# Norms by token tile, first chunks with the tokens stationary, in a two-block transformer kernel

## What was changed

Each norm now runs by token tile: the first tile's rows are turned ahead of the last product of the stage before, and the second tile's after the first tile has gone through both first chunks. ScalarE and VectorE each bring half of the 128-column blocks, scaled, from PSUM to SBUF (`row_part`, `row_parts`); ScalarE rounds four blocks to the high part and VectorE forms the low part. An FFN's first two chunks are now the two halves of the contraction, each with 256 columns of both weights, and go through `rows_pass` with 128 tokens stationary and 512 weight columns moving. Their result is copied to SBUF by ScalarE and transposed back to columns (`first_turn`). The mixer's first chunk becomes `fv`, by tokens. At norm 3 ScalarE handles the first tile's sigmoids and root before the second tile's sigmoids.

```diff
-IN2_COLS = [("fq", 0), ("fk", 512), ("misc", 1), ("misc", 0), ("fq", 256), ("fk", 768), ("fv", 1024), ("iq", 2184),
+IN2_COLS = [("fv", 1024), ("fq", 0), ("fk", 512), ("misc", 1), ("misc", 0), ("fq", 256), ("fk", 768), ("iq", 2184),
     ("fv", 1280), ("dq", 1544), ("dq", 1800), ("ga", 2480), ("ga", 2736), ("ga", 2992), ("ga", 3248),
     ("gb", 3504), ("gb", 3760), ("gb", 4016), ("gb", 4272)]
 FOX = 8
...
-FIRST = [(psX, 2, 3), (psX, 2, 3), (psA, 0, 1)]
+H_BANK = {1: psA, 2: psX, 3: psA, 4: psX, 5: psX}
...
-    def row_hi(m, gain, shift):
-
-        for k in range(KT):
-            act.wait_ge(sem("h_turned"), 4 * (m - 1) + k // 2 + 1)
-            a_.activation(hh[:, k, :], h_of[m][:, k, :], ACT.Identity, bias=shift(k), scale=gain(k)).then_inc(sem("hhi_ready"), 1)
+    def row_part(m, t, k, gain, shift):
+
+        act.wait_ge(sem("h_turned"), 2 * (m - 1) + t + 1)
+        a_.activation(nb2[:, k, tile_of(t)], h_of(m, k, t), ACT.Identity, bias=shift(k), scale=gain(k)).then_inc(sem("part_act"), 1)
+
+    def row_hi(m, t, c):
+
+        act.wait_ge(sem("part_act"), 2 * h_at(m, t, c) + 2)
+        act.wait_ge(sem("part_dve"), 2 * h_at(m, t, c) + 2)
+        a_.copy(hh[:, 4 * c:4 * c + 4, tile_of(t)], nb2[:, 4 * c:4 * c + 4, tile_of(t)]).then_inc(sem("hhi_ready"), 1)
+
+    def rows_hi(m, t, gain, shift):
+
+        if m > 2:
+            act.wait_ge(sem("gains_set"), 1 if m == 3 else 3)
+        for c in range(2):
+            for k in (4 * c, 4 * c + 2):
+                row_part(m, t, k, gain, shift)
+            row_hi(m, t, c)
...
     row_root(1, 0)
+    hi(OUT1 + 5)
+    rows_hi(1, 0, lambda k: colA("norm_ffn", k), lambda k: zero)
     row_square(1, 1, 0)
-    hi(OUT1 + 5)
     row_square(1, 1, 1)
     row_root(1, 1)
-    row_hi(1, lambda k: colA("norm_ffn", k), lambda k: zero)
+    rows_hi(1, 1, lambda k: colA("norm_ffn", k), lambda k: zero)
 
...
-    hi(PGATE + 4)
     act.wait_ge(sem("row_root"), 4)
+    a_.preload_act_table_set("sigmoid_and_others")
 
     def gate_sig(n):
 
...
         act.wait_ge(*((sem("pg_rows"), n + 1) if n < 2 else (sem("wt_used"), PGATE + n + 1)))
         if n >= 2:
             act.wait_ge(sem("x_ready"), X_PGATE + n - 1)
-        a_.activation(f_s[:, n % 2, :], psX[:, 2 * c + t, :], ACT.Sigmoid, scale=st(rs_at + t)).then_inc(sem("pg_sig"), 1)
-
-    for n in range(3):
+            act.wait_ge(sem("gain_square"), n - 1)
+        a_.activation(f_s[:, n % 2, :], psX[:, n, :], ACT.Sigmoid, scale=st(rs_at + t)).then_inc(sem("pg_sig"), 1)
+
+    for n in range(2):
         gate_sig(n)
-        if n:
-            row_square(3, 0, n - 1)
-            gain_square(0, n - 1)
-    hi(PGATE + 5)
-    gate_sig(3)
+    hi(PGATE + 4)
     a_.preload_act_table_set("natural_log_exp_and_others")
-    row_square(3, 1, 0)
-    gain_square(1, 0)
+    for n in range(2):
+        row_square(3, 0, n)
+        gain_square(0, n)
     gain_bias(0)
     gain_root(0)
-    row_square(3, 1, 1)
+    a_.preload_act_table_set("sigmoid_and_others")
+    for n in range(2, 4):
+        gate_sig(n)
+    a_.preload_act_table_set("natural_log_exp_and_others")
+    hi(PGATE + 5)
+    rows_hi(3, 0, lambda k: gain2[:, k:k + 1], lambda k: modT[:, k:k + 1])
+    for n in range(2):
+        row_square(3, 1, n)
+        gain_square(1, n)
     gain_bias(1)
-    gain_square(1, 1)
     gain_root(1)
-    row_hi(3, lambda k: gain2[:, k:k + 1], lambda k: modT[:, k:k + 1])
+    rows_hi(3, 1, lambda k: gain2[:, k:k + 1], lambda k: modT[:, k:k + 1])
...
-    def row_lo(m, gain, shift=None):
-
-        def scaled(k):
-            dve.wait_ge(sem("hhi_ready"), KT * (m - 1) + k + 2 - k % 2)
+    def row_parts(m, t, gain, shift=None):
+
+        dve.wait_ge(sem("h_turned"), 2 * (m - 1) + t + 1)
+        for k in range(1, KT, 2):
+            dst, src = nb2[:, k, tile_of(t)], h_of(m, k, t)
             if shift is None:
-                v_.scalar_tensor_tensor(hl[:, k, :], h_of[m][:, k, :], gain(k), hh[:, k, :].bitcast(F32),
-                                        ALU.mult, ALU.subtract).then_inc(sem("hlo_ready"), 1)
+                v_.tensor_scalar(dst, src, gain(k), None, ALU.mult).then_inc(sem("part_dve"), 1)
             else:
-                v_.scalar_tensor_tensor((nb2 if m == 3 else nb)[:, k, :], h_of[m][:, k, :], gain(k), hh[:, k, :].bitcast(F32),
-                                        ALU.mult, ALU.subtract).then_inc(sem("h_rest"), 1)
-
-        def shifted(k):
-            dve.wait_ge(sem("h_rest"), KT * (m - 3) + k + 1)
-            v_.tensor_scalar(hl[:, k, :], (nb2 if m == 3 else nb)[:, k, :], shift(k), None, ALU.add).then_inc(sem("hlo_ready"), 1)
-
-        for k in range(KT):
-            scaled(k)
-            if shift and k:
-                shifted(k - 1)
-        if shift:
-            shifted(KT - 1)
+                v_.tensor_scalar(dst, src, gain(k), shift(k), ALU.mult, ALU.add).then_inc(sem("part_dve"), 1)
+
+    def row_lo(m, t, c):
+
+        dve.wait_ge(sem("part_dve"), 2 * h_at(m, t, c) + 2)
+        dve.wait_ge(sem("hhi_ready"), h_at(m, t, c) + 1)
+        v_.tensor_tensor(hl[:, 4 * c:4 * c + 4, tile_of(t)], nb2[:, 4 * c:4 * c + 4, tile_of(t)],
+                         hh[:, 4 * c:4 * c + 4, tile_of(t)].bitcast(F32), ALU.subtract).then_inc(sem("hlo_ready"), 1)
...
     lo(OUT1 + 3)
-    x_update(X_OUT1, 0, psX[:, 0, :], (sem("out1_rows"), 1))
+    x_update(X_OUT1, 0, psX[:, 0, :], (sem("out_rows"), 1))
     lo(OUT1 + 4)
-    x_update(X_OUT1, 1, psX[:, 2, :], (sem("out1_rows"), 2))
+    x_update(X_OUT1, 1, psX[:, 2, :], (sem("out_rows"), 2))
+    row_scale(1, 0)
     x_update(X_OUT1, 2, psX[:, 1, :], (sem("wt_used"), OUT1 + 3))
-    row_scale(1, 0)
+    row_parts(1, 0, lambda k: colA("norm_ffn", k))
+    row_lo(1, 0, 0)
     x_update(X_OUT1, 3, psX[:, 3, :], (sem("wt_used"), OUT1 + 4))
+    row_lo(1, 0, 1)
+    lo(OUT1 + 5)
     row_scale(1, 1)
-    lo(OUT1 + 5)
-    row_lo(1, lambda k: colA("norm_ffn", k))
+    row_parts(1, 1, lambda k: colA("norm_ffn", k))
+    row_lo(1, 1, 0)
+    row_lo(1, 1, 1)
...
             if n == 2 and f == 1:
-                modulation(3, psX[:, 0, :], 24, 64)
+                row_scale(4, 0)
+                modulation(3, psX[:, 3, :], 24, 64)
                 gains(1)
                 gains(2)
+            if n == 3 and f < 2:
+                row_parts(m, 0, gain, shift)
+                row_lo(m, 0, 0)
...
+    row_lo(2, 0, 1)
     lo(PLE + 1)
-    row_lo(2, lambda k: colA("norm_ple", k))
+    row_parts(2, 1, lambda k: colA("norm_ple", k))
+    row_lo(2, 1, 0)
+    row_lo(2, 1, 1)
     lo(PLE + 2)
...
+        if n == 1:
+            lo(PGATE + 4)
+            row_scale(3, 0)
+        if n == 2:
+            row_parts(3, 0, lambda k: gain2[:, k:k + 1], lambda k: modT[:, k:k + 1])
+    row_lo(3, 0, 0)
+    row_lo(3, 0, 1)
+    lo(PGATE + 5)
     row_scale(3, 1)
-    lo(PGATE + 5)
-    row_lo(3, lambda k: gain2[:, k:k + 1], lambda k: modT[:, k:k + 1])
+    row_parts(3, 1, lambda k: gain2[:, k:k + 1], lambda k: modT[:, k:k + 1])
+    row_lo(3, 1, 0)
+    row_lo(3, 1, 1)
...
-    def gemm_pair(b, banks, m):
-
+    def rows_pass(b, bank, half, t, m):
+
+        have_hi(b)
+        pe.wait_ge(sem("hhi_ready"), h_at(m, t, half) + 1)
+        pe.wait_ge(sem("hlo_ready"), h_at(m, t, half) + 1)
+        wh, wl = (kview(x[b % 3], 4) for x in (whi, wlo))
+        for k in range(4):
+            kk = 4 * half + k
+            pe.matmul(bank, hh[:, kk, tile_of(t)], wh[:, k, :], start=(kk == 0), stop=False, skip_group_check=True)
+            pe.matmul(bank, hl[:, kk, tile_of(t)], wh[:, k, :], start=False, stop=False, skip_group_check=True)
         have(b)
-        wh, wl = (kview(x[b % 3], KT) for x in (whi, wlo))
-        for k in range(KT):
-            pe.wait_ge(sem("hhi_ready"), KT * (m - 1) + k + 1)
-            for t in range(2):
-                dst = banks[0][:, 256 * t:256 * t + 256]
-                pe.matmul(dst, wh[:, k, P * t:P * t + P], hh[:, k, :], start=(k == 0 and t == 0), stop=False, skip_group_check=True)
-                pe.matmul(dst, wl[:, k, P * t:P * t + P], hh[:, k, :], start=False, stop=False, skip_group_check=True)
-        for part, buf in enumerate((whi, wlo)):
-            if part:
-                have(b + 1)
-            else:
-                have_hi(b + 1)
-            w = kview(buf[(b + 1) % 3], KT)
-            for t in range(2):
-                for k in range(KT):
-                    pe.matmul(banks[1][:, 256 * t:256 * t + 256], w[:, k, P * t:P * t + P], hh[:, k, :],
-                              start=(part == 0 and k == 0 and t == 0), stop=False, skip_group_check=True)
-        for n in range(2):
-            wh = kview(whi[(b + n) % 3], KT)
-            for k in range(KT):
-                if n == 0:
-                    pe.wait_ge(sem("hlo_ready"), KT * (m - 1) + k + 1)
-                for t in range(2):
-                    ins = pe.matmul(banks[n][:, 256 * t:256 * t + 256], wh[:, k, P * t:P * t + P], hl[:, k, :],
```

(140 more changed lines are left out.)

135 lines of the change are left out of this document (76 added, 59 removed).

## What the kernel has to compute

```python
def first_block(x, ...):
    h = rmsnorm(x, norm_mix_g)
    ...
    x = x + concat([o_da, o_hg]) @ w_out
    x = x + conv_glu(rmsnorm(x, norm_ffn_g), w_gate, w_up, conv_w, conv_b, w_down)   # norm 1, FFN1
    gate = sigmoid(rmsnorm(x, norm_ple_g) @ w_ple_gate)                              # norm 2, PLE gate
    x = x + (p @ w_ple) * gate
    return rmsnorm(x, final_norm_g)

def second_block(x, c, ...):
    mod = (silu(c) @ ada_w + ada_b).reshape(B, 3, 3, D)
    h = modulate(x, norm_g[0], mod[:, 0, 0], mod[:, 0, 1])                           # norm 3, FFN2
    x = x + 0.5 * mod[:, 0, 2] * swiglu(h, ffn1_w1, ffn1_w3, ffn1_w2)
    h = modulate(x, norm_g[1], mod[:, 1, 0], mod[:, 1, 1])                           # norm 4, mixer
    x = x + mod[:, 1, 2] * hybrid_mixer(h, w_in, ...)
    h = modulate(x, norm_g[2], mod[:, 2, 0], mod[:, 2, 1])                           # norm 5, FFN3
    return x + 0.5 * mod[:, 2, 2] * swiglu(h, ffn2_w1, ffn2_w3, ffn2_w2)
```

## Where the time went without the edit

| | before |
|---|---|
| time, median of three runs | 1009.8 us (1009.45 to 1010.17) |
| time of the profiled execution | 1015.88 us |
| span of the profiled execution | 1014.1 us |
| TensorE busy (PE) | 948.5 us, 94% |
| VectorE busy (DVE) | 796.2 us, 79% |
| ScalarE busy (ACT) | 535.0 us, 53% |
| mean granted TensorE clock | 0.975 of full speed |

### Profiler output for the unedited kernel

One profiled execution on the slowest core, in us unless ns is written; L12 is line 12 of the kernel. 1 busy time (PEld: TensorE's weight loads), 2 busy tenths in 40 slices (PEclk: granted clock), 3 DMA queues, 4 the chain that ended last, 5 costly groups with the idle time before them and its releaser, 6 DMA issues.

```text
span 1014.1 us, 14293 instructions
## 1 busy us (share of the span) xinstructions
PE 948.5 (94%) x5619; PEld 828.6 (82%) x5619; DVE 796.2 (79%) x1062; ACT 535.0 (53%) x686; POOL 9.7 (1%) x13
## 2 busy tenths in 40 slices
PE   6989979999999998898999989999999989999993
PEld 6989847888888887787888878988889788888883
DVE  6797985698989876869999988888965887855552
ACT  4778265554454466735444447556476464444440
POOL 1000000000000000000000000000000000000000
PEclk9999998999999999798999999999999999999997
DMA  7653321677776757298998867553243658655621
GB/s 242 224 184 125 125 84 42 228 263 254 269 242 233 271 190 267 84 227 329 319 380 301 308 177 156 178 167 116 93 125 125 206 170 296 236 194 185 204 86 62
DMA packets 141305, 201.94 MB, mean 199 GB/s; under 512 B 13392, under 2 KB 111690, under 8 KB 141258
## 3 DMA queue, kind: packets, MB, share of 16 engines
q1 hardware_dynamic: 140730, 199.72, 59.9%
q0 software_dynamic: 528, 1.59, 0.5%
HBM read 200.23 MB, written 1.06 MB: 199 GB/s over the span
## 4 chain that ended last, share of the span: by engine, by line
issue 41%; PE 35%; DVE 12%; DMA 5%; ACT 5%; SPq 2%; POOL 0%; DVEq 0%; ACTq 0%; POOLq 0%
PE psX L1860 13%; PE psX L1825 7%; PE psA L2140 3%; PE psA L2141 3%; PE psA L2147 3%; DVE wlo L1023 3%; DMA scr<-in_ada_w 2%; ACT whi L500 2%; DMA raw<-in_w_in 1%; PE psX L1837 1%; DMA gate_rows<-modT 1%; PE psX L1839 1%; PE psX L1838 1%; DVE scr L1207 1%; SPq L374 1%
## 5 line engine op out<-in xcount | busy, mean ns | idle before, releaser
L1023 DVE TENSOR_TENSOR wlo<-raw,whi 128x2048 fp32r<-128x2048 f32 x151 | 345.1, 2287 | 80.4 <-ACT whi L500 80.1
L500 ACT CAST whi<-raw 128x2048 fp32r<-128x2048 f32 x150 | 285.9, 1911 | 119.3 <-PE psA L2147 80.9
L1860 PE MATMUL psX<-hboth,whi 128*128 128x512 f32 x960 | 228.4, 390 | 0.0
L1860 PEld LDWEIGHTS psX<-hboth,whi 128*128 128x128 f32 x960 | 178.1, 188 | 35.6
L1825 PEld LDWEIGHTS psX<-hboth,wlo 128*128 128x128 f32 x1184 | 151.0, 191 | 5.2 <-DVE wlo L1023 0.5
L1825 PE MATMUL psX<-hboth,wlo 128*128 128x256 f32 x1184 | 153.8, 283 | 0.3 <-DVE wlo L1023 0.3
L2140 PE MATMUL psA<-whi,oh 128*128 128x512 f32 x264 | 105.9, 401 | 7.0 <-DVE ol L1449 7.0
L757 ACT COPY scr<-psX 128x512 f32<-128x512 f32 x60 | 35.2, 587 | 137.3 <-PE psX L1825 137.3
L2141 PE MATMUL psA<-whi,ol 128*128 128x512 f32 x264 | 105.1, 398 | 0.0
L2147 PE MATMUL psA<-wlo,oh 128*128 128x512 f32 x264 | 68.6, 391 | 0.0
L2140 PEld LDWEIGHTS psA<-whi,oh 128*128 128x128 f32 x264 | 51.0, 193 | 17.5 <-ACT whi L500 4.1
(11 more groups left out here) (379 smaller groups left out, 1467.3 us busy)
## 6 DMA issues: line engine op xcount, KB each, us to landing
raw<-in_ffn_w SPq DMA_DIRECT2D x66, 1024.0 KB, 5.6
scr<-in_ada_w SPq DMA_DIRECT2D x36, 1024.0 KB, 7.8
raw<-in_w_in SPq DMA_DIRECT2D x33, 1024.0 KB, 5.5
raw<-in_w_ffn_gate SPq DMA_DIRECT2D x11, 1024.0 KB, 5.4
raw<-in_w_ffn_up SPq DMA_DIRECT2D x11, 1024.0 KB, 5.3
raw<-in_w_ffn_down SPq DMA_DIRECT2D x11, 1024.0 KB, 4.9
raw<-in_w_out SPq DMA_DIRECT2D x8, 1024.0 KB, 5.0
raw<-in_w_ple_gate SPq DMA_DIRECT2D x4, 1024.0 KB, 5.0
```

The source lines that it names most:

```text
L500: a_.copy(whi[b % 3][:, :], raw[b % 3][:, :]).then_inc(sem("hi_ready"), 1)
L1023: v_.tensor_tensor(wlo[b % 3][:, :], raw[b % 3][:, :], whi[b % 3][:, :].bitcast(F32), ALU.subtract).then_inc(sem("lo_ready"), 1)
L1860: pe.matmul(psX[:, 2 * n + t, :], kview(whi[b % 3], KT)[:, k, P * t:P * t + P], hboth[:, k, :, :].rearrange("p x s -> p (x s)"), start=(k ...
```

## Measured

New time over old: 1.0284, so slower.

| | before | after |
|---|---|---|
| time, median of four runs each | 1009.98 us (1009.45 to 1015.28) | 1040.06 us (1037.29 to 1042.01) |
| ratio after to before | | 1.0284, 95% interval 1.0242 to 1.0325 |
| time of the profiled execution | 1015.88 us | 1042.01 us |
| span of the profiled execution | 1014.1 us | 1040.2 us |
| TensorE busy (PE) | 948.5 us | 957.3 us |

A forecast was written before the change was run, and what follows sets the result against it. TensorE, 94% busy, was taken to set the pace. Norm terms of -0.6, +5.6, +5 and +2 summed to +12 us, less two for slack; forecast 1020 us, between 1009 and 1027.

The forecast's parts named there:

- The second chain's length: Behind the second tile's transposes at the norms: TensorE has nothing left while ScalarE and VectorE work, about 2.2 us.
- norm 3 brings its first matmul no earlier: FFN2's norm: two more ScalarE table loads of 1.28 us precede the first tile's chain, so the first matmul gains nothing.
- the sum: Whole kernel: the changes at FFN1, FFN2, mixer and FFN3 norms add to +12 us, before two are taken off.
- FFN1 -0.6: FFN1's norm: the gain and the new wait nearly cancel, -0.6 us.
- the PLE gate and norm 3 with FFN2 +5.6: FFN2's norm: behind an unchanged first matmul lie the second chain, the turn back and one tile's transposes, +5.6 us.
- the mixer +5: Mixer input: residual update and first product wait; time without products grows from 4.55 to about 9.5 us, +5.
- FFN3 +2: FFN3's norm: the turn waits for the row scale and the second chain is bare, +2 us.
- Two off for slack in later stages: Whole kernel: two us taken off the +12 us sum because later stages have slack.
- The rival, that the passes cover the second chain: Norms: stationary-token passes cover the second chain, no clock fall at restart, waits go without new ones: 1003 us; faster 0.18.

## Looking back

### Why the prediction had the side right and the size wrong

**The main cause that runs isolate is the chain between transposes and product, which now runs once for each tile, with TensorE idle behind the second tile's transposes.** ScalarE and VectorE scale the blocks, ScalarE rounds, VectorE forms the remainder, and only then the product starts: 2.44 to 3.76 us after the second tile's transposes, at four norms, 11.2 us of standing. With these transposes moved ahead of matmuls that don't need them, the kernel took 1030.48 us where the changed kernel took 1040.51 on the same chip: 10.0 of its 28.2 us over the kernel before. By the mean clocks of four executions each, I estimate that some 4 of the 10 are half clock that no longer occurs (53.5 us of it in place of 61.8). With the second product fed from the first tile's columns, so that nothing waited for the second chain, the kernel took 1030.02 us. The two ways of taking this wait away come out alike (ratios 1.0176 and 1.0178 to the kernel before), though each leaves 4 to 5 us of other waits. The other 18 us are read from the profiles below; no run takes them apart.

**The second chain's length was foreseen.** The prediction put it at 2.2 us; at the FFNs it measures 2.44 to 2.50, and 3.76 at the mixer, where the product asks for both halves of the tile.

**That norm 3 brings its first matmul no earlier held:** 415.53 us from the start against 414.15. The waits ahead of its transposes fell from 6.5 to 3.3 us, but 5.6 came behind them, where two table loads of 1.28 us on ScalarE (at 407.30 and 409.88) stand around the transposes and ahead of the first tile's chain. The prediction missed a third piece of ScalarE's work there: the rounding of a weight chunk that is wanted only in the second pass, 1.90 us at 411.18, also stands ahead of the chain. No run moved it.

**The failed step: the sum priced each wait at its own length and put nothing behind it.** Predicted and measured, from two profiles of the changed kernel: FFN1 -0.6, measured +2.1 and +0.5; the PLE gate and norm 3 with FFN2 +5.6, measured +10.3 and +7.3 (8.7 and 5.7 to the first wide matmul, 1.6 behind it); the mixer +5, measured +12.1 and +12.2; FFN3 +2, measured +3.9 both times. Together +28 and +24 where the sum said +12, and +10 with two taken off.

- Half clock had no term. At FFN3 the granted clock averaged 0.94. In a run that left FFN3's norm alone and kept the clock at 1.00 there, the stretch took 26.68 us in place of 28.18, 2.4 more than in the kernel before and near the +2 of the sum. At the gate and norm 3 the two profiles differ by 3.0 us (0.87 and 0.92); the second lies 1.7 us above the sum with FFN2, 1.4 of them because the first matmul comes that much later. At the mixer's norm, 0.81 in 17.7 us, the products lose some 3 us by their spacing (626.5 to 629.5 and 636.4 to 640). By the mean clock of the whole span the changed kernel ran at half clock for 66.6 us and 58.0 in its two profiles (twice what the clock lacks of 1, times the span), the kernel before for 50.7. At half clock half the time is lost, so I estimate 4 to 8 us of the 30 from this; the mean clocks of all executions on the chip of the second profile give 7 (61.8 against 47.6 us). Useless matmuls in the waits gave 1037.81 us, with the ratio's interval overlapping that of the change, and the same whole clock came up in places without them, so which part of it the waits cause isn't settled.
- The mixer is the largest miss, but not by its standing. The time without products after the down product was to grow from 4.55 to about 9.5 us; counted up to the second tile's product, without the first one, it is 8.8 (3.99, then 1.03 of transposes and 3.76). What the sum left out is the 3 us at half clock, 1.4 us in which the down product lasts longer with the first tile's transposes inside it, and 3.2 us of waiting, 45 us later, for a PSUM bank that VectorE is still normalising. Giving that chunk another bank only moved this wait to another line, and the mixer's stretch stayed at 210.17 us (209.72 before the edit). Why VectorE is late there, no run isolates.
- FFN1's term left out a price that the prediction itself gives. 1.8 us saved, 2.2 of second chain, 1.7 for turning the product back and 0.6 saved come to +1.5, not -0.6. With the clock alike in both kernels (0.93 and 0.94) +2.1 was measured; the turn back took 1.25 us (199.93 to 201.18).
- "Two off for slack in later stages" was wrong. The bodies of FFN1 and FFN3 kept their length within 1 us, and nothing gave back what the norms lost, with one exception: a new wait of 6.3 us ahead of the modulation product in FFN2, which the prediction didn't see, cost next to nothing. With VectorE's pieces of this product put back in their old place the wait went, but the down product lasted 166.36 us in place of 159.59, and the kernel took 1042.17 us.

**The rival, that the passes cover the second chain, failed on where one line stands.** The second tile's transposes stand behind both passes of the first tile, so no pass is left to cover anything. Standing between the two they are covered: with that edit in the FFNs alone the kernel took 1033.49 us, some 7.5 less by the ratios.

**What stays.** With these transposes moved at all four places (at the mixer 2.34 of the 3.76 us stay bare) the kernel is still 18 us longer than the one before. The profiles, 15.8 us apart, place it, less some 2 us gained elsewhere: 4.3 us at the PLE gate and norm 3, 1.9 in FFN2, 9.4 in the mixer's stretch, 1.5 at FFN3. The largest waits there are the first tile's chain (5.6 us at norm 3, 4.0 at the mixer, both unchanged by that edit) and the 3.2 for VectorE ahead of attention. Part of the first tile's chain is bare for the remainder's sake: with the high parts multiplied first, the waits for both tiles fell from 21.3 to 15.3 us and the kernel took 1033.29. How the rest divides between the first tile's chain, the turn back and the clock, no run shows.

### What to carry to other kernels

Splitting a norm by tiles runs the chain from transposes to product twice, so count the matmuls that stand behind each tile's transposes and don't need that tile before counting the waits ahead of the transposes. Here even the kernel with such matmuls behind both sets stayed 1.8% slower. Let a product begin with the part that is ready first, block by block. Price a wait of TensorE together with the matmuls at half clock that may follow it, and look further on for a wait that the new order of chunks brings.

### What the runs showed of the hardware

The clock behind a wait of 2.5 us isn't fixed by the program. The stretch of FFN1's norm ran at a granted clock of 0.94 in 27.12 us in one profile of the changed kernel, and at 1.00 in 25.52 us in another, with the same wait of 2.44 us in both: 1.6 us of difference from one execution to the next. The second of the two (stretch, length, busy us and instructions of PE, PEld, DVE, ACT and POOL, granted clock, DMA share, GB/s):

```profile
175.43:200.95 25.52, 22.39 (x109) 17.83 (x107) 15.88 (x23) 16.34 (x32) 0.00 (x0) 1.00 0.55 185
```

At the gate and norm 3 the two differ by 3.0 us (65.88 and 62.91); at FFN3 they agree (0.94 in 28.18 and 28.15 us). The Trainium skill, page "TensorE: Matmul & The Clock Gate", section "What's actually happening", calls the number of slow matmuls at a kernel's start "run-variable"; these two profiles show the same in the middle of one. So differences of 1 to 3 us between single profiles of such kernels say little until the clock of the stretch has been read.
